# Loading the last three heads of W_q in six transfers of unequal height

**Trace summary.** One profiled execution on the slowest core, in us unless ns is written; L12 is line 12 of the kernel. 1 busy time (PEld: TensorE's weight loads), 2 busy tenths in 40 slices (PEclk: granted clock), 3 DMA queues, 4 the chain that ended last, 5 costly groups with the idle time before them and its releaser, 6 DMA issues.

```text
span 798.4 us, 7592 instructions
## 1 busy us (share of the span) xinstructions
PE 673.9 (84%) x2208; PEld 363.8 (46%) x2208; DVE 516.7 (65%) x1363; ACT 242.6 (30%) x615; POOL 495.8 (62%) x533
## 2 busy tenths in 40 slices
PE   7998998899998889789888888977677777777776
PEld 5777676364444435345544454533223323333222
DVE  5565279939657676767676766566667676764444
ACT  6668455233132313113131313121212121212110
POOL 5011037677677777777777777677777767777750
PEclk9999998899999999999999999999999999998999
DMA  9945449999999999999999999999999999999995
GB/s 324 334 166 172 144 155 387 407 407 357 407 406 409 410 408 409 410 409 409 409 410 409 409 409 411 409 409 409 409 410 410 409 408 409 409 409 409 410 409 206
DMA packets 90087, 297.88 MB, mean 373 GB/s; under 512 B 8761, under 2 KB 14018, under 8 KB 90050
## 3 DMA queue, kind: packets, MB, share of 16 engines
q0 software_dynamic: 73728, 268.47, 84.7%
q1 hardware_dynamic: 16306, 28.97, 10.5%
q10 hardware_dynamic: 16, 0.00, 0.0%
HBM read 296.36 MB, written 1.05 MB: 373 GB/s over the span
## 4 chain that ended last, share of the span: by engine, by line
DMA 55%; PE 23%; POOL 7%; DVE 7%; issue 4%; ACT 2%; SPq 1%; POOLq 0%; DVEq 0%; ACTq 0%
DMA u_row<-in_peer_u_dram,expert 32%; DMA v_row<-in_peer_v_dram,expert 21%; PE bank L1568 11%; POOL v_row L542 4%; PE bank L1300 4%; PE bank L1486 3%; DVE u_row L1191 3%; POOL u_row L528 2%; PE xg L1433 2%; PE bank L1433 2%; DMA w_raw<-in_w_in_dram 1%; ACT w_hi L602 1%; PE bank L1321 1%; DVE soft L946 1%; DVE w_lo L903 0%
## 5 line engine op out<-in xcount | busy, mean ns | idle before, releaser
L1568 PE MATMUL bank<-v_row,diag 128*128 128x512 f32 x1002 | 479.4, 627 | 106.6 <-DMA v_row<-in_peer_v_dram,expert 103.2
L1191 DVE CUSTOM_DVE_ANT_0 u_row<-u_row,xg 128x1024 f32<-128x1024 f32 x254 | 308.1, 1220 | 191.1 <-DMA u_row<-in_peer_u_dram,expert 183.2
L1568 PEld LDWEIGHTS bank<-v_row,diag 128*128 128x128 f32 x1002 | 192.9, 200 | 351.2 <-issue 305.5
L528 POOL DMA_INDIRECT u_row<-in_peer_u_dram,expert x254 | 238.1, 937 | 98.4 <-issue 48.2
L542 POOL DMA_INDIRECT v_row<-in_peer_v_dram,expert x256 | 240.7, 940 | 81.8 <-issue 66.8
L815 ACT ACTIVATE h_gelu<-h_dot 128x4 f32<-128x4 f32 x64 | 13.1, 205 | 379.2 <-DVE h_dot L1191 379.2
L822 ACT ACTIVATE diag<-ident,act_w 128x128 f32<-128x128 f32 x251 | 85.5, 391 | 4.8 <-DVE act_w L1202 3.2
L429 POOL TENSOR_TENSOR normed<-qk_raw,t_qk_rs 128x512 f32<-128x512 f32 x4 | 4.1, 1048 | 55.8 <-DVE t_qk_rs L1027 55.8
L1300 PE MATMUL bank<-w_hi,xn_hi 128*128 128x512 f32 x80 | 32.3, 404 | 2.4 <-ACT qk_raw L637 2.4
L1300 PE MATMUL bank<-w_hi,xn_lo 128*128 128x512 f32 x80 | 31.3, 391 | 0.0
L1300 PE MATMUL bank<-w_lo,xn_hi 128*128 128x512 f32 x80 | 31.1, 389 | 0.0
(11 more groups left out here) (197 smaller groups left out, 579.2 us busy)
## 6 DMA issues: line engine op xcount, KB each, us to landing
w_raw<-in_w_in_dram SPq DMA_DIRECT2D x11, 1024.0 KB, 8.9
w_raw<-in_w_out_dram SPq DMA_DIRECT2D x4, 1024.0 KB, 5.2
v_row<-in_peer_v_dram,expert POOLq DMA_INDIRECT x256, 21.6
u_row<-in_peer_u_dram,expert POOLq DMA_INDIRECT x254, 21.5
wq<-in_peer_w_query_dram SPq DMA_DIRECT2D x3, 1024.0 KB, 10.6
wq_rest<-in_peer_w_query_dram SPq DMA_DIRECT2D x1, 3072.0 KB, 22.2
x_sb<-in_x_dram SPq DMA_DIRECT2D x2, 512.0 KB, 4.5
w_raw<-in_w_in_dram SPq DMA_DIRECT2D x2, 512.0 KB, 5.7
```

The source lines that it names most:

```text
L528: pool.indirect_dma_start(u_row(n)[:, :], None, peer_u[0], bass.IndirectOffsetOnAxis(ap=expert[:, u, s:s + 1], axis=0))\
L1191: dve.tensor_tensor_reduce(out=row[:, :], in0=row[:, :], in1=xg_row, scale=1.0, scalar=0.0, op0=ALU.mult, op1=ALU.add, accum_out=h_dot[:, ...
L1568: ins = mm(ps[y_bank(h, c)][:, :], diag[:, m % DIAG_RING, :], v_row(n)[:, c * COLS:(c + 1) * COLS], start=False, stop=True, skip_group_che ...
```

**Old kernel.**

| what | before |
|---|---|
| time, median of 3 runs (lowest to highest) | 800.47 us (798.7 to 801.68) |
| profiled execution: its own time | 800.22 us |
| profiled execution: span | 798.4 us |
| busy share of the span: TensorE, VectorE, GpSimd, ScalarE | 84%, 65%, 62%, 30% |
| gathers' queue: data, share of 16 DMA engines | 268.47 MB, 84.7% |
| queue of SyncE's loads: data, share of 16 DMA engines | 28.97 MB, 10.5% |
| transfer of `wq_rest`: data, issue to landing | 3072 KB, 22.2 us |
| chain that ended last, shares: DMA, TensorE, GpSimd, VectorE | 55%, 23%, 7%, 7% |
| rate of all DMA over 740 to 760 us | 410 GB/s |

**Reference program.**

```python
def peer_ffn(x, w_query, sub_keys, u, v):          # x: 256 tokens, in chunks of 128
    def chunk(xc):
        q = (xc @ w_query).reshape(128, 8, 2, 128)   # w_query: 1024 x 2048, 256 columns a head
        sc = einsum('chpd,hpnd->chpn', q, sub_keys)  # scores against two sets of 128 keys
        s1, i1 = top_k(sc[:, :, 0], 16)
        s2, i2 = top_k(sc[:, :, 1], 16)
        ...                                          # the best 16 of the 256 sums
        experts = take_along_axis(cand_idx, pos, axis=-1)
        g = softmax(best, axis=-1)
        h = gelu(einsum('cd,chkd->chk', xc, u[experts]))
        return einsum('chk,chkd->cd', h * g, v[experts])
```

**Change tried.** The source of `wq_rest` is written as before; its 128 partitions are now loaded by six transfers one behind the other, and TensorE waits for all six.

```diff
+WQ_REST_PIECES = [(0, 60), (60, 28), (88, 24), (112, 8), (120, 4), (124, 4)]
...
             sp.wait_ge(x2_done, 4)
-            sp.dma_start(wq_rest[:, :, :], w_query[0, :, (WQ_ALONE + 1) * 256:].rearrange("(k p) n -> p k n", p=P))\
-              .then_inc(wq_rest_loaded, 16)
+            rest_source = w_query[0, :, (WQ_ALONE + 1) * 256:].rearrange("(k p) n -> p k n", p=P)
+            for first, count in WQ_REST_PIECES:
+                sp.dma_start(wq_rest[first:first + count, :, :], rest_source[first:first + count, :, :])\
+                  .then_inc(wq_rest_loaded, 16)
...
                 elif c == 0:
-                    pe.wait_ge(wq_rest_loaded, 16)
+                    pe.wait_ge(wq_rest_loaded, 16 * len(WQ_REST_PIECES))
```

**Predicted.** The prediction took the gathers as the bound, one engine finishing them late. Relieving it of 7.9 us, with up to 2.9 us more on others, would end 2.5 to 5 us earlier, taken as 3: 797.4 us, range 794.8 to 800.6.

**Outcome.** New time over old: 1.0254, so slower.

| what | before | after |
|---|---|---|
| time, median of 8 runs each (lowest to highest) | 800.12 us (798.7 to 801.68) | 820.35 us (819.4 to 821.63) |
| ratio to before, 95% interval | | 1.0254 [1.024, 1.0268] |
| span of the profiled execution | 798.4 us | 818.5 us |

What follows compares the result with a forecast made beforehand.

Steps and rivals of the forecast that it cites:

- the gathers bind: Where the change acts, the gathers set the kernel's time; what counts is how the load burdens the 16 DMA engines.
- the load's own landing has 18 us to spare: Load issued at 213 us, landing 22.2 us later, first read by TensorE at 253.4 us: some 18 us to spare.
- How the load is dealt to the engines: Pieces dealt in equal whole shares from the first engine: four engines carry 11 partitions, four 9, four 8, two 6, one 4, one none.
- a partition costs an engine 0.98 us: Each load partition, 24 KB, takes an engine about 0.98 us at 25 GB/s; an even load of 8 costs 7.9 us.
- the longer landing of 31 us: The load's landing grows from 22.2 us by 11/8 to 31 us, still ending before TensorE's read at 253.4 us.
- the 2.9 us of the prediction: Extra time, up to 2.9 us, on the engines that carry the most load partitions, 11 in place of 8.
- The gain that was hoped for at the end: At the last gathers, the end comes 2.5 us earlier, up to 5 us; taken as 3 us.
- the one engine that runs behind: One engine finishes the gathers last, alone at 25 GB/s; if it carries no load, it saves 7.9 us, ending near 784.5 us.
- The prediction's strongest way to a slower kernel: The engine behind at the end carries 11 partitions and ends 2.9 us later: 803.4 us; slower was given 0.05.

Runs made afterwards that it cites:

- the halves: Against the changed kernel, the load goes as two transfers, partitions 0 to 63 and 64 to 127, each from its own W_q rows; 809.11 us, ratio 1.0121.

**Why the prediction was wrong.**

**The main cause.** The place in SBUF into which the six transfers wrote their part of W_q, while the gathers were writing there too, lengthened nearly every packet on the DMA engines, the gathers' included: 164 ns became 232 to 353 ns for 42 us, and all DMA fell from 408 GB/s to between 190 and 281. The gathers, which bound the kernel, fell 17.3 us behind and finished less evenly; the last of them landed 20.1 us later, and the kernel took 820.35 us where 797.4 us had been forecast. A pair of kernels shows that the place decides: with eight transfers of 8 partitions each into partitions 0 to 63, and the other half behind them in one transfer, the packets of the first stage stayed at 163 ns and the kernel took 807.94 us; with the same transfers into 64 to 127, and 0 to 63 behind them, they took 232 ns and the kernel 816.17 us. The reading that foretold both times (808 and 815 us) is that an engine disturbs when it writes into partitions where another engine's gathers are writing; it fits, but no record tells which engine wrote which partition.

**What bounds the kernel, and the time to spare.** The prediction said that the gathers bind and that the load's own landing has 18 us to spare. Both held: the load landed at 258.1 us in place of 235.3, and TensorE first used it at 271.5, so 13 us were left; TensorE stood waiting for a v_row (16.0 us at the longest) and VectorE for u rows, not for the tile. But the landing came after 253.4 us, when the kernel before had first used the tile: some time was left only because the slower gathers held up everything else.

**How the load is dealt to the engines.** Held: 41 completion packets more, as 15, 14, 12, 8, 4 and 4 engines in place of 16 give. The Trainium skill's page "DMA: Bandwidth & Descriptors", section "Why a DMA increments its semaphore by 16 and not by 1", has that rule (the largest number up to 16 that divides the partitions), and every kernel here agrees with it: 16 more for two transfers of 64 partitions, 9 for 104 and 24, 112 for twelve transfers of 11 or 10.

**The step that failed: a partition costs an engine 0.98 us.** The prediction took that price from an engine's rate when alone, and the longer landing of 31 us from shares of 11 to 8; both assume that a packet takes as long wherever it is written. It does not, and from the first issue to the last landing the load took 46.5 us. With two transfers of 64 neighbouring partitions, all shares even, packets took 241 ns and the kernel 809.11 us; with two transfers of the even and of the odd partitions, the same shares and sizes, 163 ns and 800.63 us; halves that read the even and the odd rows of W_q took 808.04 us, so it is the writing side. The heavier share itself comes out small: three partitions more, 24 packets of 126 ns, are 3.0 us, the 2.9 us of the prediction.

**The sum that comes out.** From the first load packet's start to the last one's, the load stretches over 24.2 us more (42.0 less 17.9). While it runs, an engine moves a gather packet for each load packet (before, 1,000 gather packets began beside its 1,024). The fullest engines have 24 load packets more than before, and so moved 24 gather packets more in that time, 24 x 163 ns = 3.9 us, which is not lost. That leaves 20.3 us against 20.2 measured, of which 3.0 are the heavier share and some 17 the longer packets. The same sum gives 12.2 us for transfers of 104 and 24 partitions (measured 12.8), 14.6 with the last three transfers joined into one of 16 (14.2), 15.3 with twelve transfers of every twelfth partition (14.0) and 8.0 for the halves (8.9). For the pair above it gives 9.0 and 16.1, without the gap between the stages (7.2 and 15.5). It is worked out after the fact from each trace, and takes the last load packet to be one of a fullest engine's, as no record of the trace numbers the engines.

**The small transfers at the end.** The last three, 8, 4 and 4 partitions, are an eighth of the data and took 15.9 of the 42.0 us, with packets of 353 and 267 ns. One transfer of 16 partitions in their place took 8.0 us, and the kernel 814.96 us. That one transfer's packets were as long, 287 ns, so it gained by having fewer of them in a row on an engine. That several engines then write into a handful of partitions fits such long packets; it was argued from them and not isolated.

**The gain that was hoped for at the end.** The prediction expected the one engine that runs behind to be relieved. No relief shows: an engine still ran alone at 27 GB/s from 806 to 812 us, and the last v_row landed 20.1 us later than before. Which engine it is, before and after, stays open. The prediction's strongest way to a slower kernel, that the engine behind is one with 11 partitions, was worth 2.9 us and could not account for 20.2.

**Which engine writes where.** The Trainium skill's page "DMA: Bandwidth & Descriptors", section "The descriptor swizzle", gives for a transfer of 128 partitions the rule `engine = 8 * (partition >> 6) + ((partition >> 2) & 7)`; the fast first stage in partitions 0 to 63 (163 ns) and the slow one in 64 to 127 (232 ns) agree with it, if the eight transfers ran on the eight lowest-numbered engines. The Trainium skill's page "SBUF — State Buffer", section "Door 1: The DMA port swizzle", puts eight partitions on each of 16 ports by the same bits; by it, two engines on one port may be what the slow kernels have in common. But if each engine took four successive rows of a transfer of 64, as equal shares suggest, the transfers of even and of odd partitions would by the formula have engines in each other's places too, and they lost nothing. No run here shows the ports, or how such a transfer's rows were dealt.

**What stays open.** Two things are not explained. Transfers of even and of odd partitions ran undisturbed; the reading above asks that each engine then wrote only where its own gathers write, which no record shows. And engines that wrote nothing of the load were slowed as well: 32 to 41 us after its first packet at most four load packets were under way at once, among some 16 to 17 packets in all, and yet none of the 379 gather packets that began in that time took less than 213 ns. How the disturbance reaches the other engines is open.

**What to carry to other kernels.**

A transfer that runs beside others is not priced by its bytes per engine alone: ask into which partitions it writes while the others write, and measure it beside them. When the DMA share stays full and the GB/s fall, look at the duration of single packets before blaming queues or shares. A full-height load beside full-height gathers disturbed nothing here; cutting it at 64 partitions cost 9 us, cutting it into six unequal heights 20 us, for 3 MB.

**What the runs showed that was not expected.**

- Writes in the wrong place lengthened nearly all the packets of their stretch, not only their own: the gathers' went from 163 to 232 ns and the load's from 126 to 179 ns, both by a factor of 1.42.
- Extremely uneven shares were harmless while they lasted: with eight engines carrying the whole first stage of the load, the rate stayed at 401 to 405 GB/s. They were paid for at the end, where the DMA share of that kernel fell through 0.51, 0.41, 0.21 and 0.07 in 790 to 798 us.
- Twelve transfers, with 112 completion packets more, took 814.76 us, less than the six of the change: the number of transfers was no cost that shows.
